# Merge stage of a decoder layer: fp32 products become three fp16 products of parts and remainders

### Which function is being tuned?

```python
mix = jax.nn.sigmoid(ga) * (att @ w_up_attn) + jax.nn.sigmoid(gh) * (hgr @ w_up_hgrn)
h = h + mix @ w_out
h = h + moe(rmsnorm(h, ffn_norm_g), router_w, router_b, ...)
```

### What was edited?

The three merge weights are loaded as one fp32 tile of eight blocks at the front of the recurrence. In each of its last eight turns ScalarE writes one block, scaled by 256, as fp16, and VectorE writes what the fp16 value leaves over as a second fp16 block. In the merge stage ScalarE writes the turned rows as fp16, VectorE writes their remainder as fp16, and each fp32 product becomes three fp16 products (part x part, part x remainder, remainder x part). The scale is taken out again in the copies of `mix` and in the residual add.

```diff
+WS = 256.0
+PARTS_XW = ((0, 0), (0, 1), (1, 0))
...
 (stage_hgrn, SyncE)
-            sp.dma_start(wa[:, :, :], io["w_up_attn"][0].rearrange("(k p) n -> p k n", p=P)).then_inc(s_w, 16)
-            sp.dma_start(wh[:, :, :], io["w_up_hgrn"][0].rearrange("(k p) n -> p k n", p=P)).then_inc(s_w, 16)
+            flat = wraw[:, :, :].rearrange("p b c -> p (b c)").rearrange("p (k n) -> p k n", n=D)
+            for k0, k1, name in ((0, 4, "w_up_attn"), (4, 8, "w_up_hgrn"), (8, 16, "w_out")):
+                sp.dma_start(flat[:, k0:k1, :], io[name][0].rearrange("(k p) n -> p k n", p=P)).then_inc(s_w, 16)
             with sp.Fori(1, NT - 1) as i:
...
             load_v(NT - 1)
-            sp.dma_start(wo[:, :, :], io["w_out"][0].rearrange("(k p) n -> p k n", p=P)).then_inc(s_w, 16)
...
 (stage_hgrn, VectorE)
+            def split_lo(b):
+                dve.wait_ge(s_whi, b + 1)
+                dve.scalar_tensor_tensor(out=wsp[:, 1, bass.ds(b, 1), :], in0=wraw[:, bass.ds(b, 1), :], scalar=WS,
+                                         in1=wsp[:, 0, bass.ds(b, 1), :],
+                                         op0=ALU.mult, op1=ALU.subtract).then_inc(s_wlo, 1)
...
                 back(t - 1)
                 scale(t)
+                split_lo(t - 1)
...
 (stage_hgrn, ScalarE)
                 statistics(t - 1)
                 decay(t)
+                act.wait_ge(s_w, 48)
+                act.activation(wsp[:, 0, bass.ds(t - 1, 1), :], wraw[:, bass.ds(t - 1, 1), :], ACT.Copy,
+                               scale=WS).then_inc(s_whi, 1)
...
 (stage_merge, TensorE, branches)
-                for j, w in ((0, wa), (1, wh)):
-                    pe.wait_ge(s_bte, 2 * i + (j + 1))
+                for j in range(2):
+                    pe.wait_ge(s_btl, 2 * i + (j + 1))
                     for k in range(KH):
-                        for n in range(2):
-                            last = pe.matmul(ps_u[:, 2 * j + n, :], brT[:, j, k, :], w[:, k, n * 512:(n + 1) * 512],
-                                             start=(k == 0), stop=(k == KH - 1))
+                        for p, (xp, wq) in enumerate(PARTS_XW):
+                            for n in range(2):
+                                last = pe.matmul(ps_u[:, 2 * j + n, :], brT[:, j, xp, k, :],
+                                                 wt[:, wq, 4 * j + k, n * 512:(n + 1) * 512],
+                                                 start=(k == 0 and p == 0), stop=(k == KH - 1 and p == 2))
 (project: likewise with s_mtl, mixT and 8 + k)
...
 (stage_merge, ScalarE)
-                    act.copy(brT[:, j, :, :], ps_t[:, j, :].rearrange("p (k t) -> p k t", t=P)).then_inc(s_bte, 1)
+                    act.copy(brT[:, j, 0, :, :], ps_t[:, j, :].rearrange("p (k t) -> p k t", t=P)).then_inc(s_bte, 1)
...
 (stage_merge, VectorE)
+            def branches(i):
+                for j in range(2):
+                    dve.wait_ge(s_bte, 2 * i + (j + 1))
+                    dve.tensor_tensor(brT[:, j, 1, :, :], ps_t[:, j, :].rearrange("p (k t) -> p k t", t=P),
+                                      brT[:, j, 0, :, :], ALU.subtract).then_inc(s_btl, 1)
+
+            def project(i):
+                for n in range(2):
+                    dve.wait_ge(s_mte, 2 * i + (n + 1))
+                    k = slice(4 * n, 4 * n + 4)
+                    dve.scalar_tensor_tensor(out=mixT[:, 1, k, :].rearrange("p k t -> p (k t)"), in0=ps_t[:, n, :],
+                                             scalar=1.0 / WS, in1=mixT[:, 0, k, :].rearrange("p k t -> p (k t)"),
+                                             op0=ALU.mult, op1=ALU.subtract).then_inc(s_mtl, 1)
...
-            skewed(dve, ((merge, 0), (add, 1), (bias, 2), (residual, 1)))
+            skewed(dve, ((branches, 0), (project, 1), (merge, 0), (add, 1), (bias, 2), (residual, 1)))
```

More of the change, by code:

```diff
@@ L790, with stage_hgrn @@
 BIG = 1.0e37
-def stage_hgrn(nc, io, scr, ident, wa, wh, wo, s_w):
+WBLOCKS, WBLOCK = 8, 2048
+assert WBLOCKS == NT - 1 and WBLOCKS * WBLOCK == (2 * HGW + D) * D // P
+def stage_hgrn(nc, io, scr, ident, wraw, wsp, s_w, s_whi, s_wlo):
     used = []
@@ L1154, in _, with stage_merge @@
             recur(NT - 1)
-def stage_merge(nc, io, scr, ident, wa, wh, wo, s_w):
+def stage_merge(nc, io, scr, ident, wsp, s_w, s_wlo):
     used = []
@@ L1182, in stage_merge @@
         br = sb("m_br", [P, 2, HGW])
-        brT = sb("m_brT", [P, 2, KH, P])
+        brT = sb("m_brT", [P, 2, 2, KH, P], F16)
         gate = sb("m_gate", [P, 2, D])
@@ L1187, in stage_merge @@
         mix = sb("m_mix", [P, D])
-        mixT = sb("m_mixT", [P, KT, P])
+        mixT = sb("m_mixT", [P, 2, KT, P], F16)
         hin = sb("m_hin", [P, D])
@@ L1204, in stage_merge @@
         s_bt = sem("m_branches_turned")
-        s_bte = sem("m_branches_taken")
+        s_bte = sem("m_branches_hi_taken")
+        s_btl = sem("m_branches_taken")
         s_u = sem("m_branch_products_ready")
@@ L1211, in stage_merge @@
         s_mt = sem("m_mix_turned")
-        s_mte = sem("m_mix_taken")
+        s_mte = sem("m_mix_hi_taken")
+        s_mtl = sem("m_mix_taken")
         s_o = sem("m_out_product_ready")
@@ L1326, in project @@
                     if k % 4 == 0:
[L1327 to L1330, removed]
+                        pe.wait_ge(s_mtl, 2 * i + (k // 4 + 1))
+                    for p, (xp, wq) in enumerate(PARTS_XW):
+                        for n in range(2):
+                            last = pe.matmul(ps_o[:, n, :], mixT[:, xp, k, :], wt[:, wq, 8 + k, n * 512:(n + 1) * 512],
+                                             start=(k == 0 and p == 0), stop=(k == KT - 1 and p == 2))
                 last.then_inc(s_o, 1)
@@ L1342, in route @@
                 last.then_inc(s_lg, 1)
+            wt = wsp[:, :, :, :].rearrange("p c b n -> p c (b n)").rearrange("p c (k n) -> p c k n", n=D)
             pe.wait_ge(s_w, 16 * 6)
+            pe.wait_ge(s_wlo, WBLOCKS)
             skewed(pe, ((branches, 0), (project, 1), (route, 2)))
@@ L1361, in project @@
                     act.wait_ge(s_o, i)
-                    act.copy(mixT[:, 4 * n:4 * n + 4, :],
-                             ps_t[:, n, :].rearrange("p (k t) -> p k t", t=P)).then_inc(s_mte, 1)
+                    act.activation(mixT[:, 0, 4 * n:4 * n + 4, :], ps_t[:, n, :].rearrange("p (k t) -> p k t", t=P),
+                                   ACT.Copy, scale=1.0 / WS).then_inc(s_mte, 1)
             def statistics(i):
@@ L1401, in add @@
                 dve.wait_ge(s_ssq, i)
-                dve.tensor_tensor(h2[:, :], hin[:, :], ps_o[:, :, :].rearrange("p n c -> p (n c)"),
-                                  ALU.add).then_inc(s_h2, 1)
+                dve.scalar_tensor_tensor(out=h2[:, :], in0=ps_o[:, :, :].rearrange("p n c -> p (n c)"), scalar=1.0 / WS,
+                                         in1=hin[:, :], op0=ALU.mult, op1=ALU.add).then_inc(s_h2, 1)
             def residual(i):
@@ L1603 @@
 LIMIT, ALPHA = 7.0, 1.702
-WS = 256.0
 MATS = ("gate", "up", "down")
@@ L2116, in hybrid_layer @@
             clear(nc, stage_attention(nc, io, scr, ident, xnT))
[L2117 to L2120, removed]
+        s_w = ctx.enter_context(nc.semaphore("merge_weights_landed"))
+        s_whi = ctx.enter_context(nc.semaphore("merge_weights_hi_ready"))
+        s_wlo = ctx.enter_context(nc.semaphore("merge_weights_ready"))
+        with nc.sbuf_tensor("w_merge", [P, 2, WBLOCKS, WBLOCK], F16) as wsp:
+            with nc.sbuf_tensor("w_merge_raw", [P, WBLOCKS, WBLOCK], F32) as wraw:
+                stage_hgrn(nc, io, scr, ident, wraw, wsp, s_w, s_whi, s_wlo)
+            stage_merge(nc, io, scr, ident, wsp, s_w, s_wlo)
         stage_route(nc, io, scr, items, n_items, slots_i, token)
```

### Where does the old version spend its time?

The page is one execution under the profiler, slowest core; times in us unless marked ns, Lnnn a source line. Parts: engine busy times, 40 slices in busy tenths (PEclk is TensorE's granted clock), DMA queues, the critical chain, the costliest instruction groups (busy, mean ns, idle before and its releaser), DMA issues. The chain is left out here.

```text
span 3607.3 us, 64501 instructions
## 1 busy us (share of the span) xinstructions
PE 2875.9 (80%) x25403; PEld 2242.4 (62%) x25403; DVE 2054.5 (57%) x2976; ACT 1448.6 (40%) x2101; POOL 356.3 (10%) x373
## 2 busy tenths in 40 slices
PE   5958898888986776999189889889888888888970
PEld 4824444444544443444188889889888888888970
DVE  2015657648462442222367676777677677777665
ACT  2012221221213221222165655656666665665551
POOL 0010000000000000000410110111111011011013
PEclk9968899999997566999589899999999899999995
DMA  4152212101102113222478888888888888888758
GB/s 151 55 195 65 85 52 77 44 21 50 44 27 91 44 44 110 82 75 69 137 238 257 257 264 255 267 265 254 266 264 260 257 255 266 260 259 259 254 168 285
DMA packets 468042, 597.42 MB, mean 166 GB/s; under 512 B 20896, under 2 KB 420008, under 8 KB 466952
## 3 DMA queue, kind: packets, MB, share of 16 engines
q1 hardware_dynamic: 434824, 485.41, 42.3%
q0 software_dynamic: 33152, 111.15, 9.7%
HBM read 513.79 MB, written 82.72 MB: 165 GB/s over the span
## 5 line engine op out<-in xcount | busy, mean ns | idle before, releaser
L1701 DVE SCALAR_TENSOR_TENSOR e_w<-e_raw,e_w 128x2048 f16<-128x2048 f32 x384 | 872.6, 2286 | 308.0 <-ACT e_w L1696 305.6
L1793 PE MATMUL e_acc<-e_xT,e_w 128*128 128x160 f16 x12288 | 862.8, 233 | 1.0 <-ACT e_xT L1945 1.0
L1793 PEld LDWEIGHTS e_acc<-e_xT,e_w 128*128 128x128 f16 x12288 | 855.1, 98 | 1.7 <-ACT e_xT L1945 1.2
L1696 ACT ACTIVATE e_w<-e_raw 128x2048 f16<-128x2048 f32 x384 | 728.8, 1913 | 33.4 <-DMA e_raw<-in_w_gate 33.4
L1793 PE MATMUL e_acc<-e_a,e_w 128*128 128x160 f16 x6144 | 477.7, 245 | 2.6 <-DVE e_a L1910 2.5
L1793 PEld LDWEIGHTS e_acc<-e_a,e_w 128*128 128x128 f16 x6144 | 473.0, 104 | 3.0 <-DVE e_a L1910 2.7
L1784 PE MATMUL e_tr<-ident,e_xg 80*128 80x80 f16 x1024 | 73.0, 265 | 292.4 <-DMA e_xg<-scratch_xn,e_idx 292.4
L748 PE MATMUL a_ps_x<-a_fw,xnT 128*128 128x512 f32 x560 | 259.2, 602 | 0.0
L748 PE MATMUL a_ps_l<-a_fw,xnT 128*128 128x512 f32 x528 | 251.0, 607 | 7.6 <-ACT a_fst L651 7.6
L1784 PEld LDWEIGHTS e_tr<-ident,e_xg 80*128 80x128 f16 x1024 | 67.3, 141 | 298.5 <-DMA e_xg<-scratch_xn,e_idx 246.3
L574 DVE CUSTOM_DVE_ANT_0 a_lg<-a_ps_l,a_drop 128x144 f32<-128x144 f32 (+7 forms) x64 | 49.6, 774 | 304.9 <-PE a_ps_l L712 304.7
(11 more groups left out here) (263 smaller groups left out, 3101.7 us busy)
## 6 DMA issues: line engine op xcount, KB each, us to landing
e_raw<-in_w_gate SPq DMA_DIRECT2D x128, 1024.0 KB, 9.0
e_raw<-in_w_up SPq DMA_DIRECT2D x128, 1024.0 KB, 6.0
e_raw<-in_w_down SPq DMA_DIRECT2D x128, 1024.0 KB, 5.3
scratch_y<-e_yr POOLq DMA_DIRECT2D x32, 640.0 KB, 4.9
scratch_proj<-a_fst POOLq DMA_DIRECT2D x68, 256.0 KB, 2.3
scratch_y<-a_start SPq DMA_DIRECT2D x8, 2080.0 KB
a_fw<-in_w_in POOLq DMA_DIRECT2D x8, 2048.0 KB, 9.1
m_gate<-scratch_proj SPq DMA_DIRECT2D x8, 1024.0 KB, 5.1
```

The costliest lines, as they stand in the source:

```text
L1696: act.activation(w[:, q, 0, :, :], raw[:, q, :, :], ACT.Copy, scale=WS).then_inc(s_hi, 1)
L1701: dve.scalar_tensor_tensor(out=w[:, q, 1, :, :].rearrange("p k f -> p (k f)"), in0=raw[:, q, :, :].rearrange("p k f -> p (k f)"), scalar=W ...
L1793: last = pe.matmul(acc[f % ACC][:, 0:ITEM], w[:, q, wp, k, c:c + P], x[:, k, xp, :], start=(k == 0 and p == 0), stop=(k == KT - 1 and p == ...
```

### How long did it take before?

| what | value |
|---|---|
| time, median of 3 runs | 3602.28 us (3600.88, 3602.28, 3613.12) |
| span of the profiled execution | 3607.3 us |
| TensorE busy in the span | 2875.9 us (80%) |
| VectorE busy | 2054.5 us (57%) |
| ScalarE busy | 1448.6 us (40%) |
| 1300 to 1330 us (recurrence): TensorE, VectorE, ScalarE busy; granted clock | 23.95, 14.10, 8.64 us; 0.56 |
| 1600 to 1630 us (merge): TensorE, VectorE, ScalarE busy; granted clock | 28.17, 8.35, 9.25 us; 1.00 |
| experts' split, ScalarE 128x2048 to fp16 (L1696) | 1913 ns each |
| experts' split, VectorE 128x2048 remainder (L1701) | 2286 ns each |

### Did it help?

Change in run time: -0.33%.

Thirteen runs each gave 3609.54 us before (3599.80 to 3617.75) and 3596.95 us after (3586.92 to 3607.37): ratio 0.9967, 95% interval 0.9953 to 0.9982, 12.6 us less. A second set, 13 runs against 10, gave 3613.80 and 3590.25 us: ratio 0.9933, interval 0.9909 to 0.9956, 23.6 us less. The kernel is faster; the first set puts it within 0.5%, the second above.

A forecast was written before the change was run, and what follows sets the result against it. The prediction took TensorE to set the pace in the merge stage, busy about 28 of every 30 us in steady tiles. Its terms, 54 - 24 - 5 - 4 = 21 us less, gave 3581 us, range 3563 to 3601.

The forecast's parts named there:

- the price of waiting for the remainders: Merge stage: TensorE waits for VectorE's remainders, 24 us before the branch products and 5 us before the output products.
- The products: Merge stage: 96 fp16 matmuls replace 64 fp32 records a tile, 54 us less over eight tiles; slow clock returns about 4 us.
- The wait before the branch products: Merge stage: VectorE finishes the previous tile's residual before the first remainder; six tiles start 3.8 us later, 24 us in all.
- The wait before the output products: Merge stage: the mix remainder adds about 0.65 us to each tile, 5 us in all.
- The split in the recurrence: Recurrence: 2.29 us of weight split stays off the path, against 2.11 us of VectorE idle; TensorE's queue hides the rest.
- The 8 MB of weights at the front: Front of the recurrence: loading these weights could delay one load by a few us.
- The strongest way to a slower kernel: Merge stage: gaps drop the clock, fp16 products mostly at half clock, 42 us instead of 21; about 3660 us; slower 0.06.

### Why was the prediction right in its mechanism and wrong in the size of its waits?

The forecast was 21 us less, all of it from the merge stage. That stage became 14.9 us shorter in the first trace after and about as much in the second (281.5 us); the timed sets gave 12.6 us and 23.6 us less. The step that failed is the price of waiting for the remainders. The forecast put it at 24 us before the branch products and 5 us before the output products, and it measured 26 and 9.8 us; the second term, at half its size, is the larger miss. The forecast time of 3581 us also started too low, from 3602.28 us, the median of three runs; over 13 runs the kernel before took 3609.54 us, so the forecast is better read as a difference. That 23.6 us lies near 21 is luck: about 15 us of it can come from the merge stage, and the forecast put every other stage at nothing.

**The main cause.** The shorter products save TensorE 50.3 us (235.4 to 185.1 us), and 35.8 us of that come back as TensorE's waiting for VectorE's fp16 remainders (10.8 us of idle time before the products became 46.6 us). With the remainders left out and every matmul kept, the stage took 241 us and the kernel 64.6 us less than before; with the remainders kept but made ahead of the previous tile's normalization, 261.5 us and 42.9 us less. So of the 40.7 us that the remainders cost the stage, 20.2 us came from their place in VectorE's order, behind a residual that could wait. The other 20.5 us stayed with the better order: the remainder's own step on the path from turned rows to product, and the last tile's wait.

**The products (forecast 54 us less, 4 us of it lost to the clock): right.** Measured 50.3 us less. The output product of a tile takes 10.54 us in its fp16 form for 48 matmuls, 0.22 us each, as forecast; in fp32 it took 0.44 us a record and two records an instruction. "FP8 and Floating Point Precision" of the Trainium skill, under "TensorE Precision Notes", has true fp32 as four passes through the array; 2 x 0.44 against 0.22 us agrees. "TensorE: Matmul & The Clock Gate" of the Trainium skill, under "Wait — 56ns, not 53.3ns?", gives 215.7 ns from start to start at 512 columns and full clock; (10.54 - 0.38) / 47 = 0.216 us here agrees, with 0.38 us for the last matmul.

**The wait before the branch products (forecast 24 us): right in kind, 2 us short.** It rose from 9.0 to 35.0 us, 26 us. In a steady tile the gap grew from 0.29 to 4.90 us, because VectorE first ends the residual of the tile before, as was forecast.

**The wait before the output products (forecast 5 us): this term was mis-sized.** It rose from 1.8 to 11.6 us, 9.8 us. The other tiles paid about 0.75 us each (0.98 against 0.24 us in steady tiles), near the forecast. The last tile waited 4.71 us: there are no branch products left behind which VectorE can finish the residual of the tile before, so the remainder of its mix comes as late as the remainders of the branches do in the other tiles. The prediction counted the tiles of the loop's steady state and not the loop's end. With the products and both waits at their measured size the sum is 50.3 - 35.8 = 14.5 us, and the stage gave 14.9.

**The split in the recurrence (forecast: off the path): right.** With the split alone and the fp32 merge stage the ratio was 0.9999 (0.9986 to 1.0011), and the turns of the recurrence, from one result to the next and all but the last, took 23.3 to 23.9, 30.4 to 30.5 or 33.2 us with the split and without it. The 8 MB of weights at the front delayed nothing: the first result came 39.7 us after the first transposes, 39.8 us before.

**Rest of the time, not foreseen.** In the profiled pair the recurrence was 6.7 us longer after (236.3 against 229.6 us) and the experts 8.1 us shorter (1626.8 against 1634.9 us). The first is no effect of the change: in a second trace the recurrence of the unchanged kernel took 236.3 us too, and with the split and the remainders made earlier it took 229.6 us. The second is open: both traces before have 1634 to 1635 us, both after 1626 to 1627 us, and other kernels with the same experts' code lie between (1627.4 us without remainders, 1630.1 us with the split alone, 1631.8 us with the remainders made earlier). Nothing here shows why, or whether the change does it, nor why the two timed sets differ by 11 us; 14.9 us lies inside the interval of the first and a little below that of the second.

The strongest way to a slower kernel, fp16 products mostly at half clock, did not come: the granted clock of the stage fell from 0.94 to 0.88, and the products still took 50.3 us less than in fp32. The clock's part is small: over the eight tiles the branch products took 12.9 us more than the equally many output products (99.0 against 86.1 us), where in fp32 they took 10.2 us more (122.8 against 112.6 us). It does not hang on the length of the gap alone: in steady tiles 48 branch products took 12.25 us behind a gap of 4.90 us and still 12.10 us behind one of 1.69 us, with only short fp32 transposes and router products ahead of the gap in both.

### What carries over to other kernels?

When a product is split into parts, ask what the second part waits for: it adds a step between the copy and the matmul, and that step stands in the queue of an engine whose other work may be less urgent. Put it ahead of work with slack, and look at the last turn of a skewed loop by itself, where nothing hides it. Before a small difference is believed, take a second trace of the unchanged kernel and see which stages move by themselves.

### What did the runs show of the hardware that was not expected?

In the seven traces the recurrence's turns, from one result to the next and all but the last, take one of a few lengths, 23.3 to 23.9, about 30.5 and 33.2 us, in one fixed cyclic order, and only the place of entry differs from run to run. With the split or without it, the granted clock goes with the length: 0.50 in a 33.2 us turn, 0.56 in one of 30.5 us, 0.79 in one of 23.8 us and 0.86 in one of 23.3 us, for the same 140 matmuls. Where the cycle is entered moved the stage between 226.9 and 236.4 us in the seven traces, nearly two thirds of what the whole change brings to the merge stage. The fp32 merge stage moved too: 296.6 and 296.5 us in two traces of the kernel before (granted clock 0.94), 305.7 us in the one trace with the same instructions behind a recurrence that carried the split (0.91). Whether that was chance or comes with that kernel is not shown.
